# First group of a depthwise convolution: all 31 taps on VectorE, with no diagonal products on TensorE

## What was changed

`CV` says how many diagonal weight tiles of four taps a group has. It becomes 0 for group 0: no diagonal products, no evictions of them, one weight load fewer. The first tap of each of the four channel blocks is then written by VectorE as multiply and add of the bias, after the last z unit; the order of instructions has 124 taps for group 0 in place of 108. Beside the gate stage a unit that has no window sum or pooled row gets two taps, and every fifth gets one; before, one and two took turns. `conv(3)` ahead of the first unit and `beside_first` are unchanged.

```diff
-CV = (1, 2)
+CV = (0, 2)
...
 def cv_seq(G):
-    return [("c", G, c, t) for c in range(4) for t in range(len(TILES[G]))]
+    return [("c", G, c, t) for c in range(4) for t in range(len(TILES[G]))] if CV[G] else []
...
             for _, _, c, t in z_units(0):
                 unit(("z", 0, c, t), ("win", 0, c))
-            conv(0)
             qs = q_seq(0)
...
             for _, _, c, t in z_units(0):
                 z(0, c, t)
-            conv(0)
             qs = q_seq(0)
...
                     acc = c32[G][:, c, 0:Np]
+                    if (G, k) == (0, 0):
+
+                        e.wait_ge(pe_u.s, pe_u.at(z_units(0)[-1]))
+                        e.wait_ge(v_un.s, v_un.at(("z", 0, c, 1)))
+                        e.tensor_scalar(out=acc, in0=ubuf[:, c, 0:Np], scalar1=cc(C_WDW + c * CONV_W), scalar2=cc(C_BDW + c), op0=ALU.mult, op1=ALU.add).then_inc(v_cv.s, 1)
+                        continue
                     if k == 4 * CV[G]:
...
                 elif i in (3, 6, 9, 12):
                     pooled(0, i // 3 - 1)
                 else:
-                    conv(1 + i % 2)
+                    conv(1 if i % 5 == 0 else 2)
             down_phase(0, 1)
```

## What the kernel has to compute

```python
def hybrid_layer(x, conv_prev, pool_prev, pos0, ...):
    x = x + 0.5 * swiglu(rmsnorm(x, g1), w1g, w1u, w1d)
    h = rmsnorm(x, gm)
    z = h @ w_in + b_in
    u = z[..., :C_CONV] * jax.nn.sigmoid(z[..., C_CONV:2 * C_CONV])
    p_in = z[..., 2 * C_CONV:]
    u_ext = jnp.concatenate([conv_prev.astype(u.dtype), u], axis=1)
    c = depthwise_causal_conv(u_ext, w_dw, b_dw)      # width 31, per channel
    c = jax.nn.silu(layernorm(c, ln_g, ln_b))
    p_ext = jnp.concatenate([pool_prev.astype(p_in.dtype), p_in], axis=1)
    q = multiscale_pool(p_ext, pos0, w_pool, pool_scale)
    x = x + jnp.concatenate([c, q], axis=-1) @ w_out + b_out
    x = x + 0.5 * swiglu(rmsnorm(x, g2), w2g, w2u, w2d)
    return x, u_ext[:, -CONV_HIST:], p_ext[:, -POOL_HIST:]
```

## Where the time went without the edit

| | |
|---|---|
| time, median of 3 runs | 1192.24 us (1192.21 to 1192.78) |
| the profiled execution's own time | 1195.29 us |
| its span, the slowest core | 1193.4 us |
| granted TensorE clock of the cores | 0.992 to 0.998 |
| TensorE (PE) busy | 1169.7 us, 98% |
| VectorE (DVE) busy | 638.6 us, 54%, 790 instructions |
| ScalarE (ACT) busy | 402.6 us, 34% |
| GpSimd (POOL) busy | 98.8 us, 8% |
| share of PE in the chain that ended last | 94% |
| VectorE line L1002 (taps, group 0) | x108, 134.4 us, mean 1277 ns |
| VectorE line L1002 (taps, group 1) | x92, 114.9 us, mean 1295 ns |

### Profiler output for the unedited kernel

How to read it: one execution, slowest core, us unless ns; L and a number is a source line. 1 busy time by engine, 2 the same in 40 slices (tenths; PEclk the granted TensorE clock), 3 DMA queues, 4 the chain that set the end, 5 groups by cost and what they waited for, 6 DMA issues and landing times.

```text
span 1193.4 us, 18883 instructions; the slowest of 8 cores (1188.5 to 1193.4 us)
## 1 busy us (share of the span) xinstructions
PE 1169.7 (98%) x6460; PEld 616.2 (52%) x6460; DVE 638.6 (54%) x790; ACT 402.6 (34%) x688; POOL 98.8 (8%) x178
## 2 busy tenths in 40 slices
PE   5999999999999999999999999999999999999997
PEld 4444444444466666444665444444444666666443
DVE  3233222222299899877377788899566422222232
ACT  5268511224412211243554412211356511111111
POOL 1100000010011110000100111111000100000000
PEclk8999999999999999999999999999999999999999
DMA  8999943369766664323994999966438994444221
GB/s 203 184 217 198 203 86 78 106 136 191 140 99 107 101 107 73 87 100 102 193 159 140 219 157 138 129 112 98 130 95 265 225 179 74 72 71 72 86 80 61
DMA packets 44762, 157.31 MB, mean 132 GB/s; under 512 B 5792, under 2 KB 6944, under 8 KB 44640
## 3 DMA queue, kind: packets, MB, share of 16 engines
q0 software_dynamic: 25136, 90.68, 47.9%
q1 hardware_dynamic: 13200, 43.55, 12.3%
q10 hardware_dynamic: 6336, 21.87, 4.7%
HBM read 211.60 MB, written 36.37 MB: 208 GB/s over the span
## 4 chain that ended last, share of the span: by engine, by line
PE 94%; DMA 2%; ACT 2%; issue 1%; DVE 1%; SPq 0%; ACTq 0%; DVEq 0%; POOLq 0%
PE psg L497 30%; PE psu L502 30%; PE psd L535 26%; PE psd L579 4%; PE psd L556 2%; DMA sb_stg<-xp 2%; PE pst L591 2%; DMA sb_w<-wgu 1%; PE psd L599 0%; ACT sb_xn L736 0%; PE psg L610 0%; PE psu L611 0%; ACT sb_xa L812 0%; DVE sb_stg L975 0%; DVE sb_xb L1086 0%
## 5 line engine op out<-in xcount | busy, mean ns | idle before, releaser
L535 PE MATMUL psd<-sb_w,sb_h 128*128 128x512 bf16 (+1 forms) x1496 | 326.1, 379 | 0.0
L951 DVE TENSOR_TENSOR sb_h<-psu,sb_sg 128x368 bf16<-128x368 f32 (+1 forms) x220 | 131.9, 600 | 268.0 <-PE psu L502 251.8
L701 ACT ACTIVATE sb_sg<-psg 128x368 f32<-128x368 f32 (+1 forms) x220 | 115.8, 526 | 412.2 <-PE psg L497 411.9
L535 PEld LDWEIGHTS psd<-sb_w,sb_h 128*128 128x128 bf16 (+1 forms) x1496 | 147.6, 99 | 171.7
L497 PE MATMUL psg<-sb_xb,sb_w 128*128 128x368 bf16 x1200 | 211.5, 319 | 0.3 <-ACT sb_sg L710 0.3
L502 PE MATMUL psu<-sb_xb,sb_w 128*128 128x368 bf16 x1200 | 211.5, 319 | 0.0
L497 PE MATMUL psg<-sb_xa,sb_w 128*128 128x512 bf16 x800 | 190.7, 381 | 4.8 <-ACT sb_xa L765 3.1
L502 PE MATMUL psu<-sb_xa,sb_w 128*128 128x512 bf16 x800 | 189.5, 380 | 0.0
L736 ACT ACTIVATE sb_xn<-sb_stg 128x1024 bf16<-128x1024 f32 (+1 forms) x67 | 70.8, 1056 | 251.1 <-DVE sb_stg L975 241.9
L497 PEld LDWEIGHTS psg<-sb_xb,sb_w 128*128 128x128 bf16 x1200 | 117.1, 98 | 70.3 <-issue 0.7
L502 PEld LDWEIGHTS psu<-sb_xb,sb_w 128*128 128x128 bf16 x1200 | 117.4, 98 | 69.6
(11 more groups left out here) (110 smaller groups left out, 572.2 us busy)
## 6 DMA issues: line engine op xcount, KB each, us to landing
sb_w<-wgu POOLq DMA_DIRECT2D x88, 512.0 KB, 16.8
sb_w<-wd POOLq DMA_DIRECT2D x44, 512.0 KB, 5.5
xr<-sb_stg ACTq DMA_DIRECT2D x32, 512.0 KB, 3.7
sb_stg<-xr SPq DMA_DIRECT2D x32, 512.0 KB, 4.9
sb_stg<-xp SPq DMA_DIRECT2D x30, 512.0 KB, 10.6
xr<-bout POOLq DMA_DIRECT2D x16, 512.0 KB, 9.8
sb_w<-win POOLq DMA_DIRECT2D x12, 512.0 KB, 17.6
yp<-sb_stg SPq DMA_DIRECT2D x8, 512.0 KB, 2.6
```

Of the source, the lines that this page charges most:

```text
L535: ins = e.matmul(psd[DNO[x] % 2][0:rows, :], lhsT=h[:, j, c0:c0 + rows], rhs=flat_w(n0, flat), start=(j == 0), stop=(j == JC - 1))
L701: e.activation(out=dst[:, 0:N], in_=psg[UNIT_NO[u] % 2][:, 0:N], func=AF.Silu).then_inc(a_g.s, 1)
L951: e.tensor_tensor(out=h[:, j, c0:c0 + N], in0=psu[UNIT_NO[u] % 2][:, 0:N], in1=sg_t[k][:, 0:N], op=ALU.mult).then_inc(v_un.s, 1)
```

## Timing with the edit

Run time went down by 0.52%.

The changed kernel takes 1186.89 us (median) against 1192.24 us, a ratio of 0.9948 with a 95% interval of 0.9936 to 0.9961: 5.35 us less by the medians, and 6.2 us less by the ratio (4.6 to 7.6 by its interval). The median of the changed kernel counts one execution in which a die ran at a lower clock, and the ratio leaves it out, so that the ratio is the better measure. The slowest core of the profiled execution has a span of 1184.4 us, and it is core 0, where before it was core 3 with 1193.4 us.

The account below looks back on a forecast made before the run. TensorE was taken to bound the kernel where the change acts: 7.6 us saved, about 2.5 given back in waits for banks, perhaps 0.5 returned by shorter first taps, giving 1186.7 us, range 1185.0 to 1189.2.

Parts of the forecast that it names:

- The main cause: Between the last z unit and first gate unit: 7.6 us of diagonal products leave TensorE's chain, all of it saved.
- VectorE become the slower engine: Gate stage: four two-tap units and one one-tap unit take VectorE 13.1 us against TensorE's 12.5.
- 2.5 us given back in waits for banks: Gate stage: TensorE waits for VectorE to free banks, costing about 2.5 of the 7.6 us saved.
- 0.5 for shorter first taps: Four first taps, with one tensor input, may take less than 1.28 us each, returning perhaps 0.5 us.
- The price of VectorE's work: Gate stage: VectorE's units sum to 163.4 us, from about 320.0 to near 483.4.
- The three taps ahead of the first unit: After the z stage: VectorE does three taps before its gate units, which begin at about 320.0 us.
- The 43 two-tap units: Gate stage: units with two taps take VectorE 2.86 us each.
- The eight units with window sums and pooled rows: Gate stage: these units take VectorE about 20.6 us together.
- The twelve one-tap units: Gate stage: units with one tap take VectorE 1.65 us each.
- The prediction's way to the slower side: Gate stage: two-tap units lose overlaps, 3.10 us each; VectorE ends 12 us later, time about 1199 us; slower: chance 0.04.

## Review

### Why the prediction was right in its number, and where its steps missed

**The main cause holds.** The kernel is 5.35 us faster (1192.24 to 1186.89; 6.2 us by the ratio of 0.9948) because 32 matmuls with diagonal weights, 7.6 us, left TensorE's chain between the z projection and the gate stage, and VectorE took their 16 taps almost entirely in time that it had idle. With as many matmuls on constant operands put back on TensorE, and nothing else changed, the kernel took 1192.1 us (ratio 0.9997 to the kernel before). With the new pattern of taps alone, the products kept, it took 1193.96 us (1.0013): the pattern brings nothing by itself, and costs 1.28 us.

**What VectorE gives back was mis-sized.** The prediction saw VectorE become the slower engine beside the gate stage, and it did, but by less than was charged. The sum had 2.5 us given back in waits for banks, less 0.5 for shorter first taps; the gate stage grew only from 158.80 to 159.13 us, 0.33 us. Both terms were off. With the first taps in the form with two tensor inputs the stage took 160.08 us, 1.28 us more than before the change, and this is what stands against the 2.5. The short form takes 805 ns where the other takes 1277, and returned 0.94 us, not 0.5.

The price of VectorE's work from the end of the z stage to the end of its last gate taps was put at 167.2 us and measured 164.4 (314.07 to 478.44 on core 0). The three taps ahead of the first unit were charged 3.8 us and were done 2.8 us after the z stage. The 43 two-tap units were charged 2.86 us each, 123.0 in all, and took 121.3: 2.84 each, and 2.37 for the two that hold a short first tap. The eight units with window sums and pooled rows were charged 20.6 us and took 19.3. The twelve one-tap units took 1.2 us more than was charged, 0.9 of it waits for TensorE. Together that is the 2.8 us.

The Trainium skill, "VectorE: DVE Perf Modes", section "The perf-mode tier table", gives `tensor_scalar`, which has one tensor input, twice the rate for fp32 in SBUF, and `tensor_tensor`, which has two, the plain rate. The trace agrees in direction for the pair of this case, a bf16 input accumulated in fp32: 805 ns for `tensor_scalar` against 1277 for `scalar_tensor_tensor` on the same 128x1024 block, a factor of 1.6.

**A loss elsewhere was in no term.** The prediction came to 5.5 us and treated the rest of the kernel as unmoved. On the eight cores the stretch from the z stage to the down stage gave 7.27 us, and the second half gave back 0.44 to 3.0 us (median 0.6), between the second group's diagonal products and the last down stage. The median span of the cores fell by 6.6 us. So the forecast of 1186.7 us lies beside the measured 1186.89 with a give-back that was 1.7 us too large (2.0 for 0.33), a later loss that it didn't have and that cancels a third of this, and the core-to-core spread of the start-up in between; the closeness is partly luck.

**Where the later loss comes from.** Once, near 895 us, the issue of one store on ScalarE's queue takes 0.84 to 1.73 us in the changed kernel on all eight cores, and 0.40 before. TensorE then waits 1.3 to 2.2 us for a transpose's input in place of 0.8. The fetch of a 16 KB block of instructions on queue q8, which takes 0.9 to 1.7 us, starts between 1.0 us before and 0.2 us after the start of that issue, where before the change it started 9.3 to 12.4 us ahead. q8 carries TensorE's program: it fetched 58 blocks before, 57 in the changed kernel, 58 again when 32 or 36 matmuls were added, and 57 when eight instructions were added on ScalarE. With 36 tiny matmuls at the very start, where TensorE waits anyway, the fetch moved back to 8.8 to 10.9 us ahead, the issue took 0.40 us on all cores and the loss was gone from the traces of all eight (480.5 to 480.7 us for the stretch). The time, 1185.4 us or a ratio of 0.9944, can't be told from the changed kernel's by the intervals. With eight small activations put on ScalarE instead the loss stayed on five cores of eight. That the removal of matmuls moved a fetch onto a store is thus shown; by what path a fetch holds up another engine's issue is open.

The Trainium skill, "Runtime: NRT & Kernel Launch", section "Instruction fetch mechanics", says that the program is streamed in blocks of 16 KiB and that the cost of a block's boundary is mostly hidden. The trace agrees with the size (57 fetches, 0.93 MB). The price that was found stands with one of the 57 fetches, and it appeared first on ScalarE's queue.

**How near the edge it was.** The prediction's way to the slower side, that VectorE becomes the pace of the stage, was close at hand. With two taps in every unit the stage took 170.7 us in place of 159.1 and the kernel 1198.82 us (1.0049): twelve taps more cost 0.96 us each. The size that the prediction gave it, a two-tap unit of 3.10 us because the instructions lose their overlap, was wrong: busy without a gap, the unit takes 2.84 us, and the instructions keep their overlap.

### What to carry to other kernels

Work taken off the engine that sets the chain was worth almost its full length here (7.27 of 7.6 us), since the engine that took it kept its cycle per unit close to that of the first. To judge this ahead, compare cycles start to start (2.84 and 1.64 against 2.49 us here), add them over the whole stage, and subtract the lag that double buffers allow before calling any of it a loss. The first instruction of an accumulation can be the form with a single tensor input, which needs no initial value and was shorter here (805 against 1277 ns). And when a stage far from the change moves by a microsecond on every core, look at the fetches of instruction blocks and at which issue stands beside them; a few instructions of padding where the engine waits anyway show whether that is the cause.

### What the runs showed of the hardware that was not expected

The issue of a block's store on ScalarE's queue (L455), 0.33 to 0.44 us in the kernels without the loss, took up to 1.98 us in the kernel whose first taps have two tensor inputs, and 2.59 us in that with two taps in every gate unit, when a fetch on q8 fell beside it. The four kernels without the 32 matmuls or a padding for them (57 blocks on q8, and on nearly every core a fetch within 2 us of the issue) had it on four to eight cores each (0.55 us or more), and those with a fetch 8.8 us or more ahead had it on none. Within the four the traces tell what "beside" means: the fetch has to be in flight during the issue. It was on 24 of their 32 cores, and there the issue took 0.44 to 2.59 us; on the other eight it took 0.40. Six cores as examples:

| kernel, core | fetch on q8, from the issue's start | issue |
|---|---|---|
| changed, 3 | 0.19 us after to 1.33 after | 1.73 us |
| changed, 6 | 1.01 before to 0.64 after | 1.09 |
| two taps in every unit, 6 | 0.77 before to 0.17 after | 0.55 |
| eight activations more, 2 | 0.89 before to 0.06 after | 0.44 |
| two-input first taps, 5 | 1.03 before to 0.02 before | 0.40 |
| eight activations more, 6 | 1.20 after to 2.15 after | 0.40 |

A fetch in flight is not enough by itself. On all cores of the eight kernels 219 other issues on ScalarE's queue had a q8 fetch in flight, and they took 0.33 to 0.37 us. None of these follows another issue at once, and the store that stretches does, 0.09 us after the end of the issue before it. That this is the other condition fits all traces, but no run moved the two stores apart.

On core 3 of the changed kernel the loss was 3.0 us and not 0.4 to 1.2. The windows of that core (us; busy of PE, PEld, DVE, ACT and POOL; granted clock, DMA share, GB/s):

```profile
897.50:899.70 2.20, 0.06 (x1) 0.02 (x1) 1.69 (x3) 1.62 (x4) 0.00 (x0) 1.00 1.02 350
899.70:901.00 1.30, 1.29 (x12) 0.86 (x13) 1.19 (x4) 0.00 (x0) 0.00 (x0) 1.00 0.86 221
901.00:905.00 4.00, 4.00 (x13) 1.46 (x11) 1.81 (x2) 2.36 (x4) 0.00 (x0) 0.57 0.96 236
905.00:910.00 5.00, 5.00 (x37) 2.75 (x36) 3.23 (x5) 2.35 (x4) 0.00 (x0) 1.00 0.94 338
```

TensorE idled 2.15 us, and from 901 to 905 us its granted clock was 0.57 on average, which is 1.2 GHz for most of that time, before it was back at 2.4 GHz; on core 1, with 1.76 us of idle time, and on core 5, with 2.08 us, the clock stayed at 1.00. So an issue that was 1.3 us late on another engine cost this core three: 1.3 us more of idle time, and 1.7 us at the lower clock.
